# A decoder layer on eight cores: who rounds the first chunk of the input, and who takes the last root

**Profiler page.** The page is one execution under the profiler, slowest core; times in us unless marked ns, Lnnn a source line. Parts: engine busy times, 40 slices in busy tenths (PEclk is TensorE's granted clock), DMA queues, the critical chain, the costliest instruction groups (busy, mean ns, idle before and its releaser), DMA issues.

```text
span 169.8 us, 3188 instructions; the slowest of 8 cores (167.9 to 169.8 us)
## 1 busy us (share of the span) xinstructions
PE 160.6 (95%) x1239; PEld 116.1 (68%) x1239; DVE 90.9 (54%) x189; ACT 65.1 (38%) x129; POOL 49.9 (29%) x44
## 2 busy tenths in 40 slices
PE   6986899999999999999999999999999999999990
PEld 6963566666866785378899887777787866556650
DVE  0232685775366459976940044995884376106322
ACT  3140413333223138725140252469836243135120
POOL 3003160444340503899943050333343000000001
PEclk9999999999999999999999999999999999999999
DMA  5899999999999999899968295044952979995001
GB/s 85 219 274 310 340 306 309 327 326 317 285 309 324 319 313 301 215 267 305 367 186 253 59 300 151 0 125 127 308 168 90 269 248 340 302 340 231 4 0 64
DMA packets 15135, 39.83 MB, mean 235 GB/s; under 512 B 3088, under 2 KB 3600, under 8 KB 15120
## 3 DMA queue, kind: packets, MB, share of 16 engines
q1 hardware_dynamic: 14832, 39.51, 75.2%
q10 hardware_dynamic: 288, 0.11, 0.4%
HBM read 39.35 MB, written 0.26 MB: 233 GB/s over the span
## 4 chain that ended last, share of the span: by engine, by line
PE 63%; issue 22%; DMA 7%; SPq 2%; ACT 1%; DVE 1%; POOL 1%; POOLq 0%; ACTq 0%
PE bank L889 14%; PE bank L891 12%; PE bank L890 12%; DMA raw<-in_ada 7%; PE bank L913 5%; PE bank L1032 4%; PE bank L1081 2%; PE bank L996 2%; SPq L293 2%; PE bank L992 2%; PE bank L1216 2%; PE bank L1001 2%; PE bank L1190 2%; PE bank L1235 1%; PE bank L932 1%
## 5 line engine op out<-in xcount | busy, mean ns | idle before, releaser
L343 POOL TENSOR_TENSOR w_lo<-raw,w_hi 128x768 fp32r<-128x768 f32 (+2 forms) x24 | 37.5, 1570 | 51.3 <-ACT w_hi L388 46.6
L388 ACT ACTIVATE w_hi<-raw 128x768 fp32r<-128x768 f32 (+2 forms) x24 | 16.8, 701 | 18.0 <-DMA raw<-in_w 13.2
L889 PE MATMUL bank<-w_hi,h_hi 128*128 128x264 f32 (+1 forms) x64 | 23.0, 359 | 0.0
L889 PE MATMUL bank<-h_hi,w_hi 128*128 128x512 f32 x52 | 21.7, 416 | 0.0
L890 PE MATMUL bank<-w_lo,h_hi 128*128 128x264 f32 (+1 forms) x64 | 21.6, 337 | 0.0
L891 PE MATMUL bank<-w_hi,h_lo 128*128 128x264 f32 (+1 forms) x64 | 21.5, 337 | 0.0
L891 PE MATMUL bank<-h_hi,w_lo 128*128 128x512 f32 x52 | 20.4, 393 | 0.0
L890 PE MATMUL bank<-h_lo,w_hi 128*128 128x512 f32 x52 | 20.4, 392 | 0.0
L1032 PE MATMUL bank<-raw,h_own 128*64 128x512 f32 x64 | 16.0, 607 | 0.0
L498 ACT ACTIVATE pT<-bank 128x512 f32<-128x512 f32 x12 | 7.1, 595 | 18.1 <-PE bank L1216 18.1
L889 PEld LDWEIGHTS bank<-w_hi,h_hi 128*128 128x128 f32 x64 | 12.0, 188 | 2.6 <-POOL w_lo L343 0.8
(11 more groups left out here) (205 smaller groups left out, 258.6 us busy)
## 6 DMA issues: line engine op xcount, KB each, us to landing
raw<-in_ada SPq DMA_DIRECT2D x16, 512.0 KB, 14.1
raw<-in_wq SPq DMA_DIRECT2D x8, 512.0 KB, 12.9
raw<-in_gate SPq DMA_DIRECT2D x8, 512.0 KB, 3.9
raw<-in_wz SPq DMA_DIRECT2D x8, 512.0 KB, 7.8
raw<-in_wo SPq DMA_DIRECT2D x8, 512.0 KB, 10.3
raw<-in_w SPq DMA_DIRECT2D x8, 384.0 KB, 13.3
raw<-in_w2nd SPq DMA_DIRECT2D x8, 260.0 KB, 9.1
raw<-in_fv SPq DMA_DIRECT2D x8, 256.0 KB, 4.5
```

The lines of the kernel that those rows point to most:

```text
L343: pool.tensor_tensor(w_lo[:, s, 0:w], raw[:, UNIT[u] % NRAW, 0:w], w_hi[:, s, 0:w].bitcast(F32), ALU.subtract).then_inc(split_done, 1)
L388: act.activation(w_hi[:, n % NSPLIT, 0:w], raw[:, UNIT[u] % NRAW, 0:w], ACT.Copy).then_inc(hi_done, 1)
L889: pe.matmul(dst, l_hi, r_hi, start=start, stop=False)
```

**Old kernel.**

| | us |
|---|---|
| median of 3 runs (lowest, highest) | 171.55 (171.21, 171.92) |
| the profiled execution's own time | 171.75 |
| its span, slowest core (core 2) | 169.8 |
| spans of the eight cores | 167.9 to 169.8 |
| busy in core 2: PE, DVE, ACT, POOL | 160.6, 90.9, 65.1, 49.9 |

**Reference program.**

```python
def hybrid_layer(x, c, ...):
    shift, scale, gate = jnp.split(jax.nn.silu(c) @ w_ada + b_ada, 3, axis=-1)
    h = rms_norm(x, g_pre) * (1.0 + scale[:, None, :]) + shift[:, None, :]
    proj = h @ w_in
    ...                       # forgetting attention and native sparse attention on parts of proj
    y = jnp.concatenate([y_fox, y_nsa], axis=-1) @ w_out
    return x + gate[:, None, :] * rms_norm(y, g_post)
```

**Modification.** In chunk 0, DVE makes all 512 columns of `h_hi` in one instruction, ahead of `h32` as before; ACT makes none of that chunk. `h_hi_done` counts one less from there on, and PE, POOL and DVE wait for one less.

At the end, L877 on DVE and L368 on POOL go. ACT takes the square root of `bank[5] / 1024 + eps`, with the scale as a constant and the epsilon as a column that POOL fills at the start, and DVE takes the reciprocal of that. One square root of the epsilon column, whose result nobody reads, stands on ACT after the last `pT_copy`.

```diff
@@ gpsimd
             pool.memset(hsum[:, :], 0.0).then_inc(fills_done, 1)
+            pool.memset(eps[:, :], EPS).then_inc(fills_done, 1)
@@
-            pool.wait_ge(h_hi_done, 2)
+            pool.wait_ge(h_hi_done, 1)
@@
-            pool.wait_ge(ovar_done, 1)
-            pool.tensor_tensor(rstd_o[:, :], ssq[:, 2:3], mhalf[:, 0:1], ALU.pow).then_inc(orstd_done, 1)
@@ scalar
-                n = SEQ // 2 if c == 0 else SEQ
-                act.activation(h_hi[:, c, 0:n], xT[:, c, 0:n], ACT.Identity, bias=shift[:, c:c + 1], scale=amul[:, c:c + 1])\
-                   .then_inc(h_hi_done, 1)
+                if c:
+                    act.activation(h_hi[:, c, :], xT[:, c, :], ACT.Identity, bias=shift[:, c:c + 1], scale=amul[:, c:c + 1])\
+                       .then_inc(h_hi_done, 1)
@@
+            act.activation(root_o[:, 1:2], eps[:, :], ACT.Sqrt)
             for n in range(2, NPAIR):
                 yT_copy(n)
@@
+            act.wait_ge(osum_ready, 1)
+            act.activation(root_o[:, 0:1], bank[5][:, 0:1], ACT.Sqrt, bias=eps[:, 0:1], scale=1.0 / DM).then_inc(oroot_done, 1)
@@ vector
                 if c == 0:
-                    n = SEQ // 2
-                    dve.tensor_scalar(h_hi[:, 0, n:SEQ], xT[:, 0, n:SEQ], amul[:, 0:1], shift[:, 0:1], ALU.mult, ALU.add)\
-                       .then_inc(h_hi_done, 1)
+                    dve.tensor_scalar(h_hi[:, 0, :], xT[:, 0, :], amul[:, 0:1], shift[:, 0:1], ALU.mult, ALU.add).then_inc(h_hi_done, 1)
@@
-                dve.wait_ge(h_hi_done, c + 2)
+                dve.wait_ge(h_hi_done, c + 1)
@@
-            dve.wait_ge(osum_ready, 1)
-            dve.tensor_scalar(ssq[:, 2:3], bank[5][:, 0:1], 1.0 / DM, EPS, ALU.mult, ALU.add).then_inc(ovar_done, 1)
+            dve.wait_ge(oroot_done, 1)
+            dve.reciprocal(rstd_o[:, :], root_o[:, 0:1]).then_inc(orstd_done, 1)
@@ tensor
-                pe.wait_ge(h_hi_done, c + 2)
+                pe.wait_ge(h_hi_done, c + 1)
```

More of the change, by code:

```diff
@@ L160, in core_program @@
         rinv = sb("rinv", [P, NI])
-        ssq = sb("ssq", [P, 3])
+        ssq = sb("ssq", [P, 2])
         rstd_o = sb("rstd_o", [P, 1])
         mhalf = sb("mhalf", [P, NT + 1])
+        eps = sb("eps", [P, 1])
+        root_o = sb("root_o", [P, 2])
         rows = sb("rows", [P, 2, 512])
@@ L244, in core_program @@
         y_done, yT_ready, yT_done, o_ready = (sem(n) for n in ("y_done", "yT_ready", "yT_done", "o_ready"))
-        osq_done, osum_ready, ovar_done, orstd_done, omul_done, o_done, stored = (sem(n) for n in (
-            "osq_done", "osum_ready", "ovar_done", "orstd_done", "omul_done", "o_done", "stored"))
+        osq_done, osum_ready, oroot_done, orstd_done, omul_done, o_done, stored = (sem(n) for n in (
+            "osq_done", "osum_ready", "oroot_done", "orstd_done", "omul_done", "o_done", "stored"))
         dve_own = sem("dve_own")
@@ L447, in hid_act @@
                                ACT.Tanh, scale=0.5).then_inc(hid_tanh, 1)
-            act.wait_ge(fills_done, 6)
+            act.wait_ge(fills_done, 7)
             act.wait_ge(q_used, KD)
```

**Estimate beforehand.** Bound by the slowest cores' projection start, nearly equal time after it, and a pure chain at the end. Start 0 and end -0.29 us, against the 171.55 median, gave 171.25 us (range 170.7 to 171.85).

**Outcome.** Change in run time: -0.27%.

The changed kernel takes 171.09 us, the median of 20 runs (170.61 to 174.38), against 171.58 for 20 runs of the kernel before (171.09 to 172.67). The ratio is 0.9973, interval 0.9961 to 0.9986: 0.46 us less, 0.24 to 0.67. That is within the 0.5% called no change, in the direction forecast, and more than the 0.30 forecast, which the interval takes in. Medians are those of all runs; left out of every ratio and mean are, unless it is said otherwise, runs in which the cores of one die were slowed down and runs more than 1.5% above the fastest of the same kernel.

The account below looks back on a forecast made before the run.

Parts of the forecast that it names:

- The case given most: Whole kernel: time stays within 0.5% of the kernel before, which counts as no change; chance 0.87.
- The end: After PE's last sum: root, handoff, reciprocal and wait put the last multiply-and-add at 166.14 instead of 166.43, 0.29 us less.
- handoff: At the end, ACT's root passing to DVE's reciprocal: taken as 0.07 us, up to 0.11.
- own wait: At the end, DVE waiting for its own reciprocal before the last multiply-and-add: 0.03 us.
- The second rival: At the end: a root from PSUM with a column operand costs 0.60, so nothing is gained, 171.6 us; chance 0.08.
- The table load: Before the end: ACT's 1.28 us load and the 0.28 early root hide behind PE with 0.7 us to spare.
- The start on the usual core: Chunk 0, core 2: PE starts 0.12 us earlier, but DVE and POOL sharing delays `columns(1)`; the start loses 0.1 to 0.2.
- Core 2: 0: Start on core 2: its 0.1 to 0.2 us loss is swallowed by the 0.38 wait in `ada(4)`, so net 0.
- nearly the same time passes on each: From the first projection matmuls (L992) to the end: 148.85, 148.97 and 148.76 us on cores 0, 2 and 3.
- The late block: Chunk 0's start: if the slowest core resembles core 0, its late weight block gives 0.21 less, up to 0.46; chance 0.22.
- The third rival: Chunk 1: POOL's second subtraction gets ahead of `normalise(1)`, costing 1.84 less 0.38 given back, 172.7 us; chance 0.04.
- a sign of being wrong: Chunk 0: the prediction is wrong if DVE's `h_lo` slips in ahead of POOL, delaying `w_lo` instead.

Follow-up runs that it names:

- the pair with the late block: Kernel before and changed kernel, each with the first weight block loaded one place later: 173.45 us (ratio 1.0144) and 173.19 us (1.0061).
- the tail alone: Kernel before with only the end changed, root on ACT and reciprocal on DVE: 171.06 us, ratio 1.0005.
- the head alone: Kernel before with only chunk 0's `h_hi` and its waits changed, the end as before: 171.29 us, ratio 1.0013.
- h32 on ACT: Changed kernel with chunk 0's `h32` made by ACT instead of DVE: 170.70 us, ratio 0.9988.
- the delay with the guard: Changed kernel with an extra 512-column DVE operation ahead of `h_hi`, and POOL's second subtraction held until `normalise(1)` is done: 171.26 us, ratio 1.0001.
- the run with the delay: Changed kernel with one more 512-column DVE operation, result unused, ahead of chunk 0's `h_hi`: 172.76 us, ratio 1.0087.

**Why the prediction was right or wrong.**

**Forecast and range.** 171.25 forecast, 171.09 measured, inside 170.7 to 171.85. The case given most, within 0.5%, came. That the number is so near is in part luck: the end was taken 0.05 too small and the start 0.11 too small, and the 0.09 that is lost in between was not forecast at all.

**The end: right in kind, 0.05 too small.** Forecast 0.58 from sum to multiply-and-add, measured 0.53. The terms: root 0.26 (taken 0.28), handoff 0.04 (taken 0.07; 165.21 to 165.25), reciprocal 0.16, own wait 0.03. So 0.34 saved there, not 0.29. The second rival, a root of 0.60, is out. Of the 0.34, 0.26 arrives: in the pair with the late block, clean cores need 144.63 to 144.69 from S to PE's last sum before and 144.74 to 144.78 after. These 0.09 between chunk 1 and the last sum are spread over small shifts in the middle. They come with the change of the end: on cores without a wait that stretch takes 139.04 to 139.11 with the tail alone, 138.97 and 139.02 with the head alone, and 138.97 to 139.04 before. I found no cause, and it stays open.

**The table load: right.** Hidden with room to spare; the early root took 0.20, not 0.28.

**The start on the usual core: the failed step.** The prediction said that the 0.12 "is not kept", as `columns(1)` would start near 24.35 instead of 24.22. It followed the start of a weight load. PE loads weights ahead of their turn; the matmul at 24.45 is what others wait for, and the 0.23 between the two was the cover that hid DVE's delay. Every row ahead of that was as forecast (0.55, 0.69, 2.08, `h_lo` 0.24 later), and h32 on ACT showed the other side: with the delay gone, chunk 1 is not earlier. The start gives 0.11 on most cores, and the span less S comes to 148.45 to 148.54 on clean cores, not to the 148.7 forecast.

**Core 2: 0 for another reason too.** The wait in `ada(4)` was taken for a property of core 2 that swallows shifts up to 0.38. Its size, too, was read from a weight load: at the matmul it cost 0.10. And it is drawn anew in each execution: after the change 0.73 on core 2, none on cores 1, 5 and 7, 0.16 to 0.94 on the others. Before, it stood on core 4 as well, 0.84, and that core needed 149.3 from S to the end: the prediction's "nearly the same time passes on each" rested on three cores. Where there is none, a shift at the start passes in full, as the delay with the guard shows: 0.46 later at S, and clean cores with 148.47 to 148.58 from S to the end, as without it.

**The late block: right at S, underpriced behind it.** For core 0 the prediction had 0.46 at PE's start and let `columns(1)` take it back to 0.21. `columns(1)` takes nothing back. By the rule read above, core 0 would start at 20.40 (19.71 + 0.69) instead of 20.85, 0.45 kept; where the block lands still later it is 0.55 (0.61 less 0.06), as in the pair with the late block. Four of the eight cores before (0, 3, 4 and 6) had their start set by `w_hi`, so this gain is not rare. Such a core is a candidate for the slowest, which may be why 0.46 was measured where the mean over the cores shows 0.34. Against it stands the head alone, whose mean fell by only 0.06 ± 0.045, less than the 0.11 of every core's trace. Within these errors it can't be settled.

**The third rival: real, with nearly the price named, and hardly touched.** Priced at 1.84, less 0.38 given back at `ada(4)`; measured 1.65, with nothing given back, in the run with the delay, and 1.43 on core 6 of the kernel before with the late block. Its condition was put rightly, a second block about 0.6 earlier against `h_lo`; the delay of 0.46 met it on 3 of 8 cores. What the rival leaves out is that the change moves both ways: `h_lo` is 0.24 later against S, but S is 0.11 earlier, or 0.55 with a late block. With the late block the kernel before fell into it on three cores of the traced execution, two of them at half clock as well, and the changed one on none.

**A rival that the prediction does not name.** Where PE stands long ahead of S, its clock can fall: to 0.50 on three of eight cores, behind a stand of 1.89 to 1.95 us, in the kernel before with the late block. That costs 1.56 at chunk 1 (7.22 less 5.66), about as much as the third rival. In the two profiled executions that the forecast is about, PE stands 0.65 to 1.19 ahead of S, and the clock does not fall there.

**What to carry to other kernels.**

To judge whether a delay ahead of TensorE matters, take the start of the matmul that consumes it, not of its weight load, which runs ahead of its turn; the difference is slack. Where two engines share a way and the order between them is left to arrival times, look for the later of them slipping in first: one semaphore wait removes a loss of 1.65 us, at no measurable gain on the days when it does not happen. When a stage is late, look at the granted clock before naming a culprit: a half clock and a lost turn cost nearly the same here, and two cores had both. When a kernel's time is the slowest of eight cores, read a stage against a mark inside it and compare means over cores; otherwise an edit of 0.3 us drowns in transfers that come a microsecond earlier or later.

**What was not expected of the hardware.**

- With a late block (the changed kernel, core 4) POOL's `w_lo` started at 20.30 and took 1.84, because DVE's `h_lo`, usually last, had run ahead of it in 0.69. The order of the two turns with the landing of one transfer. It turned so on five of the eight cores (0, 3, 4, 5 and 6). The prediction names this as a sign of being wrong; in the profile of the changed kernel itself no core shows it. `w_lo` took up to 2.24 then, and chunk 1 still came 5.66 to 5.68 after S.
- One column out of the accumulation banks with a column as bias takes 0.26 on ACT, one from memory without it 0.20: near the 0.18 of the small operation of the earlier trace rows, while 256 columns with two column operands take 0.60.
- A delay of DVE and one of PE's order can each be worth nothing alone and 0.2 us together (5.66, 5.72 and 5.47 from S to chunk 1).
